# A streaming encoder layer on eight cores: the MLP in two passes over its weights, with the gate stages of tiles 0 to 3 between its blocks

**Profiler page.** The page is one execution under the profiler, slowest core; times in us unless marked ns, Lnnn a source line. Parts: engine busy times, 40 slices in busy tenths (PEclk is TensorE's granted clock), DMA queues, the critical chain, the costliest instruction groups (busy, mean ns, idle before and its releaser), DMA issues.

```text
span 787.7 us, 12524 instructions; the slowest of 8 cores (783.2 to 787.7 us)
## 1 busy us (share of the span) xinstructions
PE 723.8 (92%) x3988; PEld 395.7 (50%) x3988; DVE 562.1 (71%) x932; ACT 299.9 (38%) x458; POOL 219.8 (28%) x231
## 2 busy tenths in 40 slices
PE   2889899999899999999999999999999999999950
PEld 0445455555455555555555555555555555554420
DVE  3689989999858666566656665666546568688986
ACT  3425635361662112211221122112255657566860
POOL 1457465757221000000000000000001246446772
PEclk9999999999999999999999999999999999999985
DMA  9977100005627220220220320411400001111006
GB/s 189 182 125 228 48 1 2 1 0 107 111 36 121 54 54 1 55 54 1 54 54 0 56 54 1 76 31 22 87 1 1 2 12 66 33 66 33 1 2 260
DMA packets 10513, 44.97 MB, mean 57 GB/s; under 512 B 1360, under 2 KB 3280, under 8 KB 8016
## 3 DMA queue, kind: packets, MB, share of 16 engines
q0 software_dynamic: 4896, 26.89, 19.5%
q1 hardware_dynamic: 5120, 16.29, 5.8%
q10 hardware_dynamic: 432, 0.98, 0.5%
HBM read 62.45 MB, written 8.59 MB: 90 GB/s over the span
## 4 chain that ended last, share of the span: by engine, by line
PE 81%; DVE 7%; issue 5%; DMA 3%; ACT 3%; DVEq 0%; POOL 0%; SPq 0%; ACTq 0%; POOLq 0%
PE ps L725 29%; PE ps L713 28%; PE ps L601 12%; PE ps L689 6%; PE ps L738 3%; DMA arena<-xt 2%; DMA arena<-w_in 2%; DVE arena L558 1%; DVE arena L577 1%; PE ps L552 1%; DVE arena L750 1%; ACT arena L748 1%; PE ps L735 1%; DVE arena L746 1%; PE ps L534 1%
## 5 line engine op out<-in xcount | busy, mean ns | idle before, releaser
L713 PE MATMUL ps<-arena 128*128 128x416 bf16 x1280 | 232.9, 341 | 0.0
L725 PE MATMUL ps<-arena 128*128 128x416 bf16 x1280 | 230.8, 339 | 1.6 <-ACT arena L718 1.6
L683 DVE TENSOR_TENSOR arena<-arena,ps 128x416 f32<-128x416 f32 x320 | 186.4, 585 | 54.9 <-PE ps L725 20.3
L718 ACT ACTIVATE arena<-arena 128x416 bf16<-128x416 f32 x160 | 87.0, 549 | 279.1 <-DVE arena L716 277.6
L713 PEld LDWEIGHTS ps<-arena 128*128 128x128 bf16 x1280 | 125.7, 98 | 101.7 <-issue 3.1
L725 PEld LDWEIGHTS ps<-arena 128*128 128x128 bf16 x1280 | 125.2, 98 | 102.2 <-issue 2.9
L716 DVE SCALAR_TENSOR_TENSOR arena<-ps,arena 128x416 f32<-128x416 f32 x160 | 94.2, 590 | 112.9 <-PE ps L713 96.4
L601 PE MATMUL ps<-arena 128*128 128x416 bf16 (+1 forms) x640 | 129.3, 354 | 23.0 <-DMA arena<-w_in 14.3
L601 PEld LDWEIGHTS ps<-arena 128*128 128x128 bf16 x640 | 63.9, 101 | 82.1 <-issue 36.6
L501 POOL TENSOR_TENSOR arena<-arena 128x416 f32<-128x416 f32 (+1 forms) x49 | 74.5, 1521 | 92.0 <-DVE arena L501 52.8
L472 ACT ACTIVATE arena<-arena 128x416 bf16<-128x416 f32 (+1 forms) x120 | 71.9, 634 | 52.9 <-DVE arena L683 37.4
(11 more groups left out here) (62 smaller groups left out, 397.9 us busy)
## 6 DMA issues: line engine op xcount, KB each, us to landing
yt<-arena SPq DMA_DIRECT2D x20, 416.0 KB, 2.9
arena<-w_up POOLq DMA_DIRECT2D x8, 1024.0 KB, 8.7
arena<-w_down POOLq DMA_DIRECT2D x8, 1024.0 KB, 8.5
arena<-xt SPq DMA_DIRECT2D x8, 832.0 KB, 8.3
arena<-w_in POOLq DMA_DIRECT2D x8, 512.0 KB, 9.8
arena<-w_out POOLq DMA_DIRECT2D x2, 1024.0 KB, 11.4
arena<-w_gate POOLq DMA_DIRECT2D x1, 2048.0 KB, 16.5
arena<-ppt POOLq DMA_DIRECT2D x5, 208.0 KB, 3.5
```

Of the source, the lines that this page charges most:

```text
L683: pg.op("dve", lambda e: e.tensor_tensor(out=xs(t, d), in0=xs(t, d), in1=PS[b][:, 0:TN], op=ALU.add), c_dve(TN), reads=[("ps", b), ("x", t ...
L713: pg.op("pe", [lambda e, k=k: e.matmul(PS[b][:, 0:TN], lhsT=UPB[j % 2][:, k, c * 128:(c + 1) * 128], rhs=hs(t, k), start=(k == 0), stop=(k ...
L718: pg.op("act", lambda e: e.activation(out=FT[w % NFT][:, c, :], in_=TMP[rs], func=AF.Square), c_act(TN), reads=[("tmp", rs)], writes=[("fT ...
L725: pg.op("pe", [lambda e, i=i, j=j, w=w, k=k: e.matmul(PS[b][:, 0:TN], lhsT=DNB[j % 2][:, k, d * 128:(d + 1) * 128], rhs=FT[w % NFT][:, k, ...
```

**Old kernel.**

| what | value |
|---|---|
| time, median of 3 runs (lowest to highest) | 789.39 us (789.0 to 789.63) |
| time of the profiled execution | 789.27 us |
| span of the profiled execution, slowest core | 787.7 us (eight cores: 783.2 to 787.7) |
| TensorE matmul busy | 723.8 us, 92% |
| VectorE busy | 562.1 us, 71% |
| ScalarE busy | 299.9 us, 38% |
| GpSimd busy | 219.8 us, 28% |
| mean granted TensorE clock of the eight cores | 0.975 to 0.983 |
| read from HBM, written to HBM | 62.45 MB, 8.59 MB |

**Reference program.**

```python
def _layer(x, p, conv_hist, pool_hist, start, g_mix, w_in, w_conv, w_pool, pool_scale, w_out,
           g_mlp, w_up, w_down, g_ple, w_ple, w_ple_gate):
    h = _rms(x, g_mix)
    z = h @ w_in                                   # 2048 columns: gate B | gate C | v | u
    ...
    a, new_conv = _conv_mix(bg, cg, v, conv_hist, w_conv)                   # 3-tap causal conv
    b, new_pool = _pool_mix(u, pool_hist, start, w_pool, pool_scale)        # trailing means, blockdiag matmul
    x = x + jnp.concatenate([a, b], axis=-1) @ w_out
    f = jax.nn.relu(_rms(x, g_mlp) @ w_up)         # 1024 -> 4096
    x = x + (f * f) @ w_down                       # 4096 -> 1024
    x = x + (p @ w_ple) * jax.nn.sigmoid(_rms(x, g_ple) @ w_ple_gate)
    return x, new_conv, new_pool
...
y_prompt = _rms(xp, g_final)                       # and the same for the sample rows
```

**Change tried.** The first pass runs all eight blocks for tiles 0, 1 and 2; the second runs blocks 0, 1 and 2 for tiles 3 and 4, then blocks 3 to 7 for tile 3, then blocks 7 down to 3 for tile 4. Each block's `down` adds to x by itself. Gate stages of tiles 0 to 3 are hung between the `down` groups of the second pass (`mids`), each with its final norm four steps later; the gate stage of tile 4 stands alone at the end. Weight blocks are loaded again for the second pass: `after(r)` names the block that a freed buffer takes next, and w_up and w_down are loaded separately, each when its own buffer comes free. `tail` becomes `late`, used for both the gate norm and the final norm of tile 4.

```diff
--- before.py
+++ after.py
@@ -513,31 +513,43 @@
                 parts //= 2
                 step *= 2
 
-        def tail(self):
-
+        def late(self, last=True):
+
+            top = 3 if last else 5
             t, n, b = self.t, self.n, nextbank()
-            i = rtrot[0] % 4
+            i = self.ri = rtrot[0] % 4
             rtrot[0] += 1
             rt, rk = self.rt, self.rk = RT[i][:, 0:n], ("rt", i)
             at = lambda k: SQA[:, k * TW0:k * TW0 + n]
-            key = lambda k: ("sq", 0, k // 2)
             for k in range(KD):
                 def square(e, k=k):
-                    if e is nc.vector:
-                        return e.tensor_tensor(out=at(k), in0=xs(t, k), in1=xs(t, k), op=ALU.mult)
-                    return e.activation(out=at(k), in_=xs(t, k), func=AF.Square)
-                pg.op(("act", "dve"), square, (c_act(n), c_dves(n)), reads=[("x", t, k)], writes=[("sqk", k)])
-                if 1 <= k <= 5:
+                    if e is nc.scalar:
+                        return e.activation(out=at(k), in_=xs(t, k), func=AF.Square)
+                    return e.tensor_tensor(out=at(k), in0=xs(t, k), in1=xs(t, k), op=ALU.mult)
+                pg.op(("act", "dve", "pool"), square, (c_act(n), c_dves(n), c_pool(n)), reads=[("x", t, k)], writes=[("sqk", k)])
+                if 1 <= k <= top:
                     pg.op("dve", lambda e, k=k: e.tensor_tensor(out=at(0), in0=at(0), in1=at(k), op=ALU.add), c_dves(n),
                           reads=[("sqk", 0), ("sqk", k)], writes=[("sqk", 0)])
-            for i, k in enumerate((0, 6, 7)):
-                pg.op("pe", lambda e, i=i, k=k: e.matmul(PS[b][:, 0:n], lhsT=ones, rhs=at(k), start=(i == 0), stop=(i == 2)), 4 * c_pe(n),
+            ks = (0,) + tuple(range(top + 1, KD))
+            for i, k in enumerate(ks):
+                pg.op("pe", lambda e, i=i, k=k: e.matmul(PS[b][:, 0:n], lhsT=ones, rhs=at(k), start=(i == 0), stop=(i == len(ks) - 1)), 4 * c_pe(n),
                       reads=[("ones",), ("sqk", k)], writes=[("ps", b)])
             pg.op("act", lambda e: e.activation(out=rt[:, 0:1], in_=epsb[:, 0:1], func=AF.Sqrt), 0.2,
                   reads=[("tmp", i) for i in range(NTMP)], writes=[rk], table="sqrt")
+            self.root(b, 1 if last else 2)
+            if not last:
+                pg.op("act", lambda e: e.activation(out=RT[(self.ri + 1) % 4][:, 0:1], in_=epsb[:, 0:1], func=AF.Sigmoid), 0.2,
+                      reads=[("ps", b)], writes=[("rt", (self.ri + 1) % 4)], table="sigmoid")
+
+        def root(self, b, parts):
+
+            n, rt, rk = self.n, self.rt, self.rk
             pg.op("act", lambda e: e.activation(out=rt, in_=PS[b][:, 0:n], func=AF.Sqrt, bias=epsb[:, 0:1], scale=1.0 / D),
                   c_acts(n), reads=[("ps", b), ("epsb",)], writes=[rk], table="sqrt")
-            pg.op("dve", lambda e: e.reciprocal(out=rt, in_=rt), 0.05 + 0.0065 * n, reads=[rk], writes=[rk])
+            q = (n + parts - 1) // parts
+            for a in range(0, n, q):
+                pg.op("dve", lambda e, a=a: e.reciprocal(out=rt[:, a:min(a + q, n)], in_=rt[:, a:min(a + q, n)]), 0.06 + 0.0065 * q,
+                      reads=[rk], writes=[rk])
 
         def S(self):
 
@@ -551,12 +563,7 @@
             rt, rk = self.rt, self.rk
             pg.op("pe", lambda e: e.matmul(PS[b][:, 0:n], lhsT=ones, rhs=SQA[:, 0:n], start=True, stop=True), 4 * c_pe(n),
                   reads=[("ones",), ("sq", 0, 0)], writes=[("ps", b)])
-            pg.op("act", lambda e: e.activation(out=rt, in_=PS[b][:, 0:n], func=AF.Sqrt, bias=epsb[:, 0:1], scale=1.0 / D),
-                  c_acts(n), reads=[("ps", b), ("epsb",)], writes=[rk], table="sqrt")
-            q = (n + 3) // 4
-            for a in range(0, n, q):
-                pg.op("dve", lambda e, a=a: e.reciprocal(out=rt[:, a:min(a + q, n)], in_=rt[:, a:min(a + q, n)]), 0.06 + 0.0065 * q,
-                      reads=[rk], writes=[rk])
+            self.root(b, 4)
             if self.full:
                 i = rtrot[0] % 4
                 rtrot[0] += 1
@@ -701,9 +708,11 @@
         pg.dma("sp", lambda e: e.dma_start(out=dst.rearrange("p (c n) -> p c n", c=4), in_=C.so), 34, reads=[("so", T)], store=True)
 
 
-    def load_w2(j):
-        pg.dma("pool", lambda e: e.dma_start(out=UPB[j % 2], in_=w_up[j].rearrange("p (k n) -> p k n", k=KD)), 2048, writes=[("up", j % 2)])
-        pg.dma("pool", lambda e: e.dma_start(out=DNB[j % 2], in_=w_down[j].rearrange("p (k n) -> p k n", k=4)), 2048, writes=[("dn", j % 2)])
+    def load_up(j):
+        pg.dma("pool", lambda e: e.dma_start(out=UPB[j % 2], in_=w_up[j % NB].rearrange("p (k n) -> p k n", k=KD)), 2048, writes=[("up", j % 2)])
+
+    def load_dn(j):
+        pg.dma("pool", lambda e: e.dma_start(out=DNB[j % 2], in_=w_down[j % NB].rearrange("p (k n) -> p k n", k=4)), 2048, writes=[("dn", j % 2)])
 
     rrot = [0]
 
@@ -730,15 +739,22 @@
 
 
 
-    def cmm(t, d):
-        hi, bp, bg = HB[t], nextbank(), nextbank()
+    def cple(t, d):
+        bp = nextbank()
         pg.op("pe", [lambda e, k=k: e.matmul(PS[bp][:, 0:TN], lhsT=wple[:, k, d * 128:(d + 1) * 128], rhs=PT[t % 2][:, k, :],
                                              start=(k == 0), stop=(k == 1)) for k in range(2)], 2 * c_pe(TN),
               reads=[("pT", t % 2), ("wple",)], writes=[("ps", bp)])
+        return bp
+
+    def cgate(t, d):
+        hi, bg = HB[t], nextbank()
         pg.op("pe", [lambda e, k=k: e.matmul(PS[bg][:, 0:TN], lhsT=wgate[:, k, d * 128:(d + 1) * 128], rhs=hs(t, k),
                                              start=(k == 0), stop=(k == 7)) for k in range(KD)], KD * c_pe(TN),
               reads=[("H", hi, k) for k in range(KD)] + [("wgate",)], writes=[("ps", bg)])
-        return bp, bg
+        return bg
+
+    def cmm(t, d):
+        return cple(t, d), cgate(t, d)
 
     def cev(t, d, banks):
         (bp, bg), qs, N = banks, rrot[0] % NTMP, N3[t]
@@ -859,8 +875,10 @@
     L = NT - 1
     state_out(CP, LASTP, st_p)
     state_out(CS, NSAMP, st_s)
-    load_w2(0)
-    load_w2(1)
+    for j in range(2):
+        load_up(j)
+        load_dn(j)
+
 
 
     fw = [0]
@@ -878,6 +896,9 @@
             dgroup(jw, t, d)
             for st in mid.get(d, ()):
                 st()
+
+    def gate(t, d):
+        cev(t, d, cmm(t, d))
 
 
     N2[2].xg()
@@ -888,87 +909,92 @@
     for d in range(KD):
         ogroup(L, d)
     N2[L - 1].xg()
-    N2[L - 1].sums()
+    N2[L - 1].pre()
     down([a0], 0)
     pg.dma("pool", lambda e: e.dma_start(out=wgate, in_=w_gate.rearrange("p (k n) -> p k n", k=KD)), 4096, writes=[("wgate",)])
     pg.dma("pool", lambda e: e.dma_start(out=wple, in_=w_ple.rearrange("p (k n) -> p k n", k=2)), 1024, writes=[("wple",)])
     loadp(0)
     loadp(1)
     a2 = up(0, 2)
+    load_up(2)
+    N2[L - 1].S()
     N2[L].xg()
+    N2[L].pre()
     down([a1], 1)
-    N2[L].sums()
-    a3 = up(0, 3)
-    down([a2], 2)
-    prev = (up(0, 4), 4)
-    down([a3], 3)
-    for j in range(1, NB - 2):
-        for t in range(NT):
-            a = up(j, t)
-            down([prev[0]], prev[1])
-            if t == 0:
-                load_w2(j + 1)
-            prev = (a, t)
-
-    j = NB - 2
-
-    def cstage(t, mid=(), early=0):
-        mid = dict(mid)
-        held = []
+    prev = (a2, 2)
+    runs = [(j, (0, 1, 2)) for j in range(1, NB)] + [(j, (3, 4)) for j in range(3)] + [(j, (3,)) for j in range(3, NB)]
+    runs += [(j, (4,)) for j in range(NB - 1, 2, -1)]
+    steps = [(r, j, t) for r, (j, ts) in enumerate(runs) for t in ts]
+    A = next(i for i, (r, j, t) in enumerate(steps) if t == 3)
+
+    def after(r):
+
+        j = 0 if r < 0 else runs[r][0]
+        for k, _ in runs[r + 1:]:
+            if k % 2 == j % 2:
+                return None if k == j else k
+        return None
+
+    mids = {}
+
+    def at(i, d, f):
+        mids.setdefault(i, {}).setdefault(d, []).append(f)
+
+    for g in range(3):
+        i = A + 4 * g
+        at(i, 7, N3[g].S)
         for d in range(KD):
-            held.append((d, cmm(t, d)))
-            if len(held) == early:
-                N3[t].S()
-                early = 0
-            if not early:
-                for d2, banks in held:
-                    cev(t, d2, banks)
-                held = []
-            for st in mid.get(d, ()):
-                st()
-        if t + 2 < NT:
-            loadp(t + 2)
-
-    def last(t):
-        NL[t].S()
-        NL[t].y((1, 4, 7) if t >= 3 else ())
-
-    pair = {0: [up(j, 0)]}
+            at(i + 1 + d // 4, 2 * (d % 4) + 1, lambda g=g, d=d: gate(g, d))
+        at(i + 3, 7, NL[g].S)
+    i = A + 12
+    at(i, 1, N3[3].S)
+    for d, (k, w) in enumerate(((0, 5), (0, 7), (1, 1), (1, 3), (1, 5), (1, 7), (2, 1), (2, 3))):
+        at(i + k, w, lambda d=d: gate(3, d))
+    at(i + 2, 3, NL[3].pre)
+    at(i + 3, 1, NL[3].S)
+    for i, (r, j, t) in enumerate(steps):
+        a = up(j, t)
```

(74 more changed lines are left out.)

**Predicted.** TensorE paces until about 730 us, then crowded gate stages and a closing chain. From 738 us, 2, 8.5, 7 and 11 us reach last x near 766; 6, 4 and 5 end the span near 780; predicted 781 us, range 774 to 789.

**After the run.** The kernel now needs 1.0% less time.

The changed kernel takes 780.71 us (median of 4 runs, 780.47 to 782.15) against 789.19 us for the kernel before on the same chip: a ratio of 0.9898, 95% interval 0.9881 to 0.9915, 8.5 us less. In this and all later ratios, executions in which one die's cores ran visibly slower at a lower clock are left out on both sides.

What follows compares the result with a forecast made beforehand.

Steps and rivals of the forecast that it cites:

- Tile 4 alone is left at the end, and the closing chain loses ten products: Kernel end: gate stages and norms of tiles 0 to 3 move between MLP blocks; of fifteen VectorE output products, ten go.
- The rest of TensorE's work ends near 738 us: TensorE behind 730 us: 23.49 us busy less 14.1 us for tile 4's gate stage leaves 9.4 us, ending near 738 us.
- 28 us from there to the last x: Tile 4's gate stage and evacuation: estimates of 2, 8.5, 7 and 11 us, from 738 us to last x near 766 us.
- Scaled copies: After TensorE's other work, before tile 4's held gate groups: the last scaled copies take some 2 us, by estimate.
- six held gate groups: Tile 4's gate stage, after the last scaled copies: six gate groups that are held take 8.5 us, by estimate.
- sums, root and reciprocal: Tile 4's gate stage, between the held gate groups and the evacuation: these take 7 us, by estimate.
- evacuating the eight groups: End of tile 4's gate stage: evacuating eight groups takes 11 us, bringing the last x near 766 us.
- Squares, root and reciprocal 6 us, five products 4 us, stores 5 us: Closing steps behind tile 4's last x, ending the span near 780 us, 8 us earlier.
- The sum: Whole kernel: span ends near 780 us, time is 1.6 us above the span, 1 us charged for loads; 781 us predicted.
- The loads cost 1 us at most: 11 more pairs of weight loads, 8.7 us each; a freed buffer has about 16.9 us before its next use; 1 us charged.
- The fear that two loads of one block take 17.4 us: One-tile blocks: non-overlapping loads against 11.25 us per block; six cost some 15 us, kernel about 796 us; chance of slower 0.11.
- The 40 more additions on VectorE: Additions of 585 ns each, a cost since the last two blocks are no longer added in TensorE.

**Why the prediction was right.**

The main cause: 12 of the 17 VectorE products that stood behind tile 4's last reciprocal, all of them final products of tiles 2 and 3, and eight of the last twelve stores stand there no longer (a thirteenth product of these tiles ran just ahead of it, at 763.71 us). That reciprocal begins at 766.58 us before and 766.89 us after; from there to the end of the span it is 21.1 us before and 12.0 us after. These 9.1 us are the gain (8.8 us of span, 8.5 us in the timed runs). VectorE's products there fell from 11.96 to 5.31 us, and from the last product to the end it is 3.9 us instead of 6.5 us; no run takes the stores apart from the products. With all final products and stores of tiles 2 and 3 put back behind the reciprocal, the changed kernel took 793.2 us, 1.0046 of the kernel before. With those products alone left out, GpSimd's among them, the kernel before took 780.8 us, a ratio of 0.9882, as fast as the change at 0.9898.

The forecast was 781 us, and 780.71 us came. Point by point:

- *Tile 4 alone is left at the end, and the closing chain loses ten products.* Right, and it is the whole gain, but seventeen products stood behind the reciprocal, not the fifteen that the forecast counted, and twelve left. Ahead of the chain, the forecast itself placed tile 4's last x no earlier than before: near 766 us, against a last sum of squares at 760.88 us in the trace of before.
- *The rest of TensorE's work ends near 738 us.* The step that was off. Its last MLP matmul began at 732.0 us. Three reasons make nearly 4 of these 6 us. TensorE's waits from 590 to 730 us fell from 3.6 to 0.4 us, of which the forecast's 738 us (9.4 us behind 730 us) left room for 1.4 us. A wait of 1.6 us for ScalarE earlier in the MLP is gone. And the 9.4 us were read from busy time, which counts the overlapping ends of matmuls; by count, 43 gate matmuls and two sums, they are 9.0 us. The rest stays open.
- *28 us from there to the last x.* It took 31.9 us, from 732.0 to 763.9 us. Scaled copies 2.3 us (2 forecast), six held gate groups 8.6 us (8.5), sums, root and reciprocal 6.0 us (7), but evacuating the eight groups 14.5 us (749.33 to 763.85 us) where 11 us were forecast. VectorE was busy 13.30 of these 14.5 us, with the squares and sums of the final norm among the gate work. The early end and the slow evacuation partly cancelled.
- *Squares, root and reciprocal 6 us, five products 4 us, stores 5 us.* Measured 5.8, 5.3 and 3.9 us.
- *The sum.* Its terms do not give the forecast: 738, 2, 8.5, 7 and 11 are 766.5 us, with 6, 4 and 5 the span ends at 781.5 us, and with the 1.6 us from span to time and the 1 us charged for the loads the time is 784 us. The forecast of 781 us came from rounding down on the way, so that 780.71 us came within 0.3 us of it is luck; by its own terms it was 3.4 us off.
- *The loads cost 1 us at most.* Right: no cost shows. TensorE waited for no weight load of the second pass, though loads went from 8.7 to 9.9 us and DMA's share from 590 to 730 us from 0.10 to 0.64. Without the 11 pairs of loads the kernel took 0.9908 of the kernel before, no less than with them. The fear that two loads of one block take 17.4 us one after the other did not come true: the loads from 450 us on took at most 13.8 us. The price of that fear did not follow either: six blocks at 17.4 less 11.25 us are 37 us, not 15.
- *The 40 more additions on VectorE.* 582 ns each, 23.3 us in all, and not seen on the path: from 590 to 730 us VectorE is busy 112.28 of 140 us and TensorE waits 0.4 us. No run takes them out alone.

What the gate stages between MLP blocks bought was not TensorE time. From its first MLP matmul to tile 4's last reciprocal the eight cores took 562.3 to 564.4 us before and 563.1 to 566.8 us after (medians 563.1 and 564.8), so up to there the changed kernel is about 1.7 us slower. TensorE's waits behind 690 us are 9.6 us before and 10.0 us after. What those waits lie in names the reason, tile 4: before, its gate norm was computed beside the gate groups of tiles 2 and 3; now no other tile's gate or MLP matmuls lie beside it, and its norm, gates and evacuation form one chain. The change also rewrote tile 4's closing norm, with more of its sums on TensorE: from its last x to the last reciprocal it is 4.2 us before (762.38 to 766.58 us) and 3.0 us after (763.85 to 766.89 us). No run puts that part back alone. What the new order did buy is room on VectorE. With the gate stages stacked, VectorE is busy 29.32 of the 30 us from 730 to 760 us, and when the 13 VectorE products of tiles 2 and 3 were forced in there in the kernel before, its last reciprocal moved from 766.58 to 785.87 us and the time rose by 1.02%. In the new order they cost nothing that shows, tile 2's between MLP blocks and tile 3's beside tile 4's first gate groups: leaving them out of the changed kernel gave 0.9909, no gain. So the order of the passes matters as the way to place the products, and the products are the gain; whether the kernel before has some other order that places them as well stays open.

The Trainium skill, page "Perfetto Trace Analysis", section "Optimization Strategy", says that where the most-contended engine changes over time, interleaving the regimes may help. This case bears it out only in part: with the final products of tiles 2 and 3 left out of both kernels, the interleaved one took 782.6 us and the other 780.8 us, no gain. And the engine whose idle time the interleaving fills (TensorE, 3.2 us from 590 to 730 us) is not the one that shortens the end (VectorE, 6.7 us less of products).

**What to carry to other kernels.**

Find the last instruction that everything must pass through (here a reciprocal), and compare when it begins and how much lies behind it before crediting a change to the engine it was made for. Outputs of earlier tiles that a scheduler leaves for the end, because nothing waits for them, are on the path all the same: they have to lie beside work that another engine paces, and such room must be shown for the engine that does them, since one attempt to push them into a full stretch cost 8.5 us here. The traffic that a second pass over the weights adds cost nothing that shows here, where each buffer's reload took less time than the work until its next use (at most 13.8 us from 450 us on, against an estimated 16.9 us, three half blocks of 5.6 us).

**What was not expected of the hardware.**

A final product on VectorE takes 0.63 us at the least in the changed kernel's trace and 1.45 us at the most. The long ones lie beside GpSimd's work. In the last stretch, five products of 128x416 beside three of GpSimd's own took 5.31 us together (one takes 1,124 ns on the mean, and they overlap a little); ten products of the kernel before that ran after GpSimd had finished took 5.62 us together, one every 0.56 us. So handing three of eight products to GpSimd gained nothing, by an estimate that no run tests: all eight on VectorE alone, at 0.56 us, would take 4.5 us, less than the 5.31 us of the split. The Trainium skill, page "SBUF — State Buffer", section "Who interferes with whom", says that a VectorE instruction with two inputs in SBUF contends with a GpSimd instruction that reads SBUF; the numbers here agree.
